# A hybrid encoder layer on two streams of tiles: the order of the steps taken from phase targets instead of a mixer lock

## The chip, the cores and the metric

The kernel runs on the 8 cores of one Trainium2 chip. Each core computes the whole layer for 4 of the 32 prompt sequences (2048 frames of 1024 values each) and for one sample sequence of 16 frames. There is no traffic between cores. The metric is the device time in microseconds of the slowest core.

## The reference

```python
D_MODEL, BATCH, SEQ, DEC_BATCH, DEC_SEQ = 1024, 32, 2048, 8, 16
D_SSM = D_CONV = 512      # 32 groups of 16 channels, 64 complex states each
CONV_WIDTH, D_FF = 31, 2816

def _swiglu(x, w1, w3, w2):
    return (jax.nn.silu(x @ w1) * (x @ w3)) @ w2

def _mixer(h, p, h0_re, h0_im, conv_buf):
    proj = h @ p['w_in']                     # 1024 -> 3584
    u, conv_a, conv_g, gate_s, gate_c = jnp.split(proj, ...)
    y_ssm, new_re, new_im = _s5(u, p, h0_re, h0_im)      # diagonal complex SSM, carried over time
    z = jax.nn.gelu(y_ssm)
    z = z * jax.nn.sigmoid(z @ p['ssm_glu_w'] + p['ssm_glu_b'])
    br_s = z @ p['ssm_out_w']
    v = conv_a * jax.nn.sigmoid(conv_g)
    vp = jnp.concatenate([conv_buf.astype(v.dtype), v], axis=1)
    new_buf = vp[:, vp.shape[1] - (CONV_WIDTH - 1):]
    c = lax.conv_general_dilated(vp, ...) + p['conv_dw_b']   # causal depthwise, 31 taps
    c = jax.nn.silu(_layernorm(c, p['conv_ln_g'], p['conv_ln_b']))
    br_c = c @ p['conv_out_w']
    mix = jax.nn.sigmoid(gate_s) * br_s + jax.nn.sigmoid(gate_c) * br_c
    return mix @ p['w_o'], new_re, new_im, new_buf

def _layer(x, p, h0_re, h0_im, conv_buf):
    x = x + 0.5 * _swiglu(_rmsnorm(x, p['ffn1_norm']), p['ffn1_w1'], p['ffn1_w3'], p['ffn1_w2'])
    m, new_re, new_im, new_buf = _mixer(_rmsnorm(x, p['mix_norm']), p, h0_re, h0_im, conv_buf)
    x = x + m
    x = x + 0.5 * _swiglu(_rmsnorm(x, p['ffn2_norm']), p['ffn2_w1'], p['ffn2_w3'], p['ffn2_w2'])
    return x, new_re, new_im, new_buf
# then a final RMSNorm; outputs: y, the SSM state and the last 30 rows of vp of every sequence
```

## The kernel before

A core's 16 prompt tiles (512 frames each) and its one 16-frame sample tile are dealt to two streams: stream 0 has 9 tiles, the sample one among them, and stream 1 has 8. A tile goes through norm, FFN1, norm, mixer, norm, FFN2, final norm. Each stream has its own x, h and g buffers, four PSUM banks taken in rotation, and a ring of five weight slabs of 512 KB at most; the weights are cast once from f32 to bf16 copies in DRAM (`cast`, on GpSimd's queue, up to CAST_AHEAD slabs ahead of the load), and every tile loads all slabs again through SyncE's queue. Set-up steps ("su") compute the state-space and convolution matrices and write them as slabs `ws`, `wt`, `wo2` and `cv`; stream 1 and the first mixer can't begin before all of them. One Python function, `make_plan`, puts the steps of both streams into one list before the program is built, and each engine's program follows that list in order, with semaphores between engines. It keeps a modelled time: a step adds its TensorE time, a "none" step makes its stream wait, the owner of the mixer lock goes first, and otherwise the stream that has had less TensorE time. The mixers share the buffers AB, XuT, XvT and MX, so only the owner of the lock runs one; they pass data through DRAM (`bu`, `bv`, `by`, `bc`) to change its layout.

Of the kernel before, what the change touches and what calls it, by code (L numbers as in the profile page):

```python
# [26 lines left out]
TP = 512  # L27
NSLOT = 5
SLOT_EL = 2048
CAST_AHEAD = 20  # L30
SETUP_STEPS = 40
# [41 lines left out]

def mixer_slabs():
    r = [("w_in", s) for s in range(6)]
    r += [("ws", q) for q in range(4)]
    r += [("w_in", s) for s in range(6, 14)]
    for q in range(4):
        r.append(("wt", q))
        if q % 2 == 0:  # L80
            r.append(("wo2", q // 2))
    r += [("cv", i) for i in range(10)]
    r += [("ssm_glu_w", 0)]
    for h in range(2):
        r += [("ssm_out_w", h), ("conv_out_w", h)]
    return r + [("w_o", s) for s in range(4)]
# [21 lines left out]
class Step:  # L108
# [3 lines left out]
    def __init__(self, name, tile, arg=None, pe=None, lat=None):  # L112
        self.name, self.tile, self.arg, self.pe, self.lat = name, tile, arg, pe, lat
# [5 lines left out]
def tile_steps(tl, c5, cs):  # L119

    T = tl.T
    c512 = c5 if T == TP else cs

    def norm(gi):
        yield Step("sq0" if gi == 0 else "none", tl, gi, lat=1.5)
        yield Step("elem", tl, gi, lat=2.0)
        for b in range(tl.nb):
            yield Step("tpose", tl, (gi, b), pe=8 * 0.06)
            yield Step("none", tl, lat=1.5)

    def acc(nm, nk, scale, gi):
        nkg = (nk + 3) // 4
        for h in range(2):
            for kg in range(nkg):
                kk = min(4, nk - 4 * kg)
                for b in range(tl.nb):
                    yield Step("acc", tl, (nm, nk, scale, gi, h, kg, nkg, kk, b), pe=kk * c5)

    def ffn(f):
        yield from norm(0 if f == "ffn1" else 2)  # L140
        for i in range(22):
            yield Step("up", tl, (f, i), pe=16 * c512)
        yield from acc(f + "_w2", 22, 0.5, 1 if f == "ffn1" else 3)
        yield Step("none", tl, lat=1.0)

    yield from ffn("ffn1")
    yield from norm(1)
    yield Step("lock", tl)
    if tl.first:
        yield Step("carry", tl)  # L150
    for pos in range(6):
        yield Step("proj", tl, pos, pe=16 * c512)
        if pos == 3 and T != TP:
            yield Step("none", tl, lat=6.0)
        if pos == 3:
            yield Step("xu", tl)
    yield Step("bv", tl, lat=2.0)
    yield Step("pre", tl)
    for q in range(4):
        yield Step("ws", tl, q, pe=16 * cs)  # L160
        yield Step("none", tl, lat=4.5)
    for pos in range(6, 14):
        yield Step("proj", tl, pos, pe=16 * c512)
    yield Step("ss", tl, pe=0.2)
    for q in range(4):
        yield Step("wt", tl, q, pe=24 * cs)
        yield Step("none", tl, lat=3.0)
        yield Step("by", tl, q)
    for j in range(10):
        yield Step("cv", tl, j, pe=16 * cs)  # L170
        yield Step("none", tl, lat=3.4 if j < 9 else 2.5)
    yield Step("ln", tl, pe=64 * cs)
    for q in range(4):
        yield Step("lnq", tl, q, lat=3.0)
    for m in range(4):
        yield Step("glu", tl, m, pe=4 * c512)
    yield Step("none", tl, lat=3.0)
    yield Step("bc", tl, lat=4.5)
    yield Step("cf", tl)
    if tl.last:  # L180
        yield Step("state", tl)
    yield Step("none", tl, lat=4.0)
    for j in range(8):
        yield Step("br", tl, j, pe=8 * c512)
    yield Step("unlock", tl)
    yield Step("none", tl, lat=1.5)
    yield from acc("w_o", 8, None, 2)
    yield Step("none", tl, lat=1.0)
    yield from ffn("ffn2")
    for b in range(tl.nb):  # L190
        yield Step("fin", tl, b, lat=2.5)
        if b:
            yield Step("out", tl, b - 1)
    yield Step("none", tl, lat=2.5)
    yield Step("out", tl, tl.nb - 1)
    yield Step("none", tl, lat=6.0 if tl.nxt is not None else 0.0)


class Plan:
# [49 lines left out]
    def add(self, st):  # L249
# [9 lines left out]
        elif nm == "tpose":  # L259
            gi, b = a  # L260
            self.bank(st, ("h", k, gi, b))
            if b + 2 < tl.nb:
                self.ft(st, ("tp", k, gi, b + 2))
        elif nm == "up":
# [6 lines left out]
            self.bank(st, ("silu", k, f, i))  # L271
            self.bank(st, ("g", k, f, i))
            self.ft(st, ("g", k, f, i))
            self.held[tl.s] = st.slots
        elif nm == "acc":
# [6 lines left out]
            if kg == 0 and b == 0:  # L282
                for b_ in range(tl.nb):
                    self.bank(st, ("xr", k, w, h, b_))
                self.acc_banks[tl.s] = st.banks
            st.banks = self.acc_banks[tl.s]
        elif nm == "carry":
            if tl.kind != "p":
                self.ft(st, ("ctp", k))
                self.bank(st, ("hvb", k))  # L290
        elif nm == "proj":
            self.slab(st, ("w_in", a), ("pj", k, a, 1))
            for i2 in range(2):
# [15 lines left out]
        elif nm == "ws":  # L309
            self.slab(st, ("ws", a), ("wsb", k, a))  # L310
            self.bank(st, ("xa", k, a))
            self.bank(st, ("xb", k, a))
        elif nm == "ss":
            self.bank(st, ("swp", k))
        elif nm == "wt":
            self.slab(st, ("wt", a), ("wt", k, a), a % 2)
            if a % 2 == 0:
                self.slab(st, ("wo2", a // 2), ("wt", k, a + 1), 1)
                self.held[tl.s] = st.slots
            else:  # L320
                st.slots.append(self.held[tl.s][1])
            self.bank(st, ("y", k, a))
        elif nm == "cv":
            self.slab(st, ("cv", a), ("cv", k, a))
            if a == 0:
                for q in range(4):
                    self.bank(st, ("cb", k, q))
                self.acc_banks[tl.s] = st.banks
            st.banks = self.acc_banks[tl.s]
        elif nm == "ln":  # L330
            self.bank(st, ("mean", k))
            self.bank(st, ("rstd0", k))
        elif nm == "glu":
# [5 lines left out]
            self.bank(st, ("gl", k, a))  # L339
            self.ft(st, ("z", k, a))  # L340
        elif nm == "state":
            self.bank(st, ("ncs", k))
            self.ft(st, ("onc", k))
            self.bank(st, ("sts", k))
            self.ft(st, ("ost", k))
        elif nm == "br":
# [11 lines left out]
        if nm == "lock":  # L358
            tl.m = self.nmix
            self.nmix += 1  # L360
        st.pool = self.ncast >= len(WQ)
        if nm != "none" or st.loads or st.casts:
            self.order.append(st)
# [5 lines left out]
def make_plan(n_seq, tiles_per_seq, do_sample):  # L369
# [13 lines left out]
    def steps_of(s):  # L383
        if s:
            yield Step("load", streams[s][0])
        yield Step("none", streams[s][0], lat=2.0)
        for tl in streams[s]:
            yield from tile_steps(tl, 0.216, 0.03)

    nset = [0]  # L390

    def setup():
        plan.add(Step("su", None, nset[0]))
        nset[0] += 1
# [7 lines left out]
    gens = [steps_of(0), steps_of(1)]  # L402
    now, ready, prog = 0.0, [0.0, 0.0], [0.0, 160.0]
    alive, want, owner, n = [True, True], [False, False], None, 0
    while alive[0] or alive[1] or nset[0] < SETUP_STEPS:
        live = nset[0] < SETUP_STEPS
        if live and ((n > 12 and n % 2 == 0) or want[0] or not alive[0]):
            setup()
            if want[0] or not alive[0]:
                continue  # L410
        n += 1
        live = nset[0] < SETUP_STEPS
        cands = [k for k in range(2) if alive[k] and not (want[k] and (owner is not None or live)) and not (k == 1 and live)]
        if not cands:
# [1291 lines left out]
```

## Time and profile before

| | before |
|---|---|
| median of 3 runs | 6748.49 us (6732.04 to 7571.87) |
| profiled execution, own time | 6749.87 us |
| its span, slowest core (5) | 6748.3 us |
| spans of the 8 cores | 6700.6 to 6748.3 us |
| TensorE (PE) busy | 5495.1 us, 81% |
| VectorE (DVE) busy | 2035.0 us, 30% |
| ScalarE (ACT) busy | 1642.3 us, 24% |
| GpSimd (POOL) busy | 765.0 us, 11% |
| DMA moved | 1180.19 MB, mean 175 GB/s |
| mean granted TensorE clock, cores | 0.911 to 0.916 |

The slowest core is profiled. Busy is the time in which an engine had at least one instruction in flight; what is missing to the span is idle time, 1253 us for TensorE. The granted clock is a share of full speed. L numbers are lines of the kernel before: L724 is the matmul of all projections from h (w1, w3, w_in, and the GLU and branch ones), L818 that of the accumulating projections (w2, w_o), L800 the transposes after a norm, L866 the convolution on slabs `cv`, L853 the products with slabs `wt` and `wo2`, L1302 the scaling of x by its norm.

### The profile page before, as it was taken

To read this page: it belongs to the slowest core of one execution; us is meant where nothing else is said; L and a number is where in the kernel's file an instruction comes from. 1 tells how busy PE (TensorE), PEld (TensorE's weight loads), DVE (VectorE), ACT (ScalarE), POOL (GpSimd) and SP (SyncE) were. 2 spreads that over 40 slices of the span, in tenths; PEclk is the share of its full clock that TensorE was granted. 3 is DMA by queue.
4 is the path that set the end of the run, shared out by engine and by line. 5 is a ranking of instruction groups with operands and counts; after the bars stand their busy time and mean duration, and the time that the engine had idled before them with its cause. 6 is when DMAs were issued, how large, how long until landed. Compare 5 with 4: busy or idle time off the path is not lost.

```text
span 6748.3 us, 92058 instructions; the slowest of 8 cores (6700.6 to 6748.3 us)
## 1 busy us (share of the span) xinstructions
PE 5495.1 (81%) x32165; PEld 2626.9 (39%) x32165; DVE 2035.0 (30%) x3483; ACT 1642.3 (24%) x2652; POOL 765.0 (11%) x1312
## 2 busy tenths in 40 slices
PE   5414887979798896979847887899889997999798
PEld 2202443434344343434423443444444443444344
DVE  3531423222222323232221224322333223323422
ACT  1111232132312222231311133222332223213221
POOL 1120011010111101011110002101111002101111
PEclk8757999989899998989968998999999999999999
DMA  9979565564746455464668665655665575456654
GB/s 151 152 143 174 172 186 160 163 187 149 198 145 183 158 175 175 153 195 149 200 184 211 200 184 175 192 166 170 189 197 173 165 222 161 167 176 177 191 193 133
DMA packets 723439, 1180.19 MB, mean 175 GB/s; under 512 B 353852, under 2 KB 453932, under 8 KB 722993
## 3 DMA queue, kind: packets, MB, share of 16 engines
q1 hardware_dynamic: 621313, 1080.99, 52.8%
q0 software_dynamic: 90592, 91.60, 8.4%
q8 instruction: 272, 4.46, 0.3%
q10 hardware_dynamic: 11088, 1.71, 0.2%
q14 instruction: 174, 1.43, 0.1%
HBM read 1134.06 MB, written 132.79 MB: 188 GB/s over the span
## 4 chain that ended last, share of the span: by engine, by line
PE 61%; DMA 14%; SPq 7%; DVE 5%; issue 5%; POOL 4%; ACT 3%; ACTq 0%; DVEq 0%; POOLq 0%
PE ps L724 40%; PE ps L818 19%; SPq L1546 5%; DMA ring<-scr_ffn_w 4%; DMA scr_ffn_w<-ffn_w 3%; DMA x<-xp 2%; PE ps L800 1%; POOL g L715 1%; SPq L1566 1%; DMA scr_w_in<-w_in 1%; POOL AB L707 1%; POOL AB L709 1%; DVE ft L1231 1%; ACT ft L1302 1%; DMA ring<-scr_cv 1%
## 5 line engine op out<-in xcount | busy, mean ns | idle before, releaser
L724 PE MATMUL ps<-h,ring 128*128 128x512 bf16 (+1 forms) x16592 | 3575.2, 373 | 391.1 <-DMA ring<-scr_ffn_w 134.3
L724 PEld LDWEIGHTS ps<-h,ring 128*128 128x128 bf16 x16592 | 1553.3, 99 | 2285.3 <-issue 579.8
L818 PE MATMUL ps<-ring,g 128*128 128x512 bf16 (+1 forms) x6760 | 1549.5, 385 | 76.0 <-DVE x L1107 36.9
L1097 DVE TENSOR_TENSOR g<-ft,ps 128x512 bf16<-128x512 f32 (+1 forms) x748 | 489.5, 657 | 2286.6 <-PE ps L724 1994.4
L818 PEld LDWEIGHTS ps<-ring,g 128*128 128x128 bf16 (+1 forms) x6760 | 655.0, 99 | 868.6 <-issue 137.9
L1330 ACT ACTIVATE ft<-ps 128x512 f32<-128x512 f32 (+1 forms) x748 | 424.6, 571 | 2223.3 <-PE ps L724 2149.2
L1295 ACT ACTIVATE junk<-x 128x1024 bf16<-128x1024 f32 (+1 forms) x260 | 274.7, 1056 | 1096.7 <-DVE x L1105 478.6
L800 PE MATMUL ps<-identb,ft 128*128 128x128 bf16 (+1 forms) x1560 | 142.6, 250 | 461.7 <-ACT ft L1302 324.8
L659 POOL TENSOR_SCALAR rs<-ss 128x1 f32<-128x1 f32 (+1 forms) x244 | 57.3, 235 | 2623.7 <-ACT junk L1295 2621.1
L1089 DVE TENSOR_TENSOR h<-ps,vcols 128x1024 bf16<-128x1024 bf16 (+1 forms) x195 | 230.8, 1206 | 319.9 <-PE ps L800 319.2
L800 PEld LDWEIGHTS ps<-identb,ft 128*128 128x128 bf16 (+1 forms) x1560 | 119.6, 113 | 499.8 <-issue 477.6
L1107 DVE SCALAR_TENSOR_TENSOR x<-ps,x 128x512 f32<-128x512 f32 (+1 forms) x260 | 165.1, 684 | 342.1 <-PE ps L818 341.8
L866 PE MATMUL ps<-MX,ring 128*128 128x64 bf16 (+1 forms) x2720 | 124.7, 203 | 162.3 <-DMA ring<-scr_cv 162.0
L1362 ACT ACTIVATE ft<-ps 128x512 f32<-128x512 f32 (+1 forms) x272 | 155.7, 573 | 384.3 <-PE ps L724 383.6
L1302 ACT ACTIVATE ft<-x,rs 128x1024 bf16<-128x1024 f32 (+1 forms) x195 | 215.9, 1142 | 97.9 <-PE ps L800 86.2
L707 POOL TENSOR_TENSOR AB<-AB,pcols 128x512 f32<-128x512 f32 (+1 forms) x64 | 67.3, 1051 | 1310.6 <-DVE AB L1216 1310.6
L715 POOL TENSOR_TENSOR g<-ft 128x512 bf16<-128x512 f32 (+1 forms) x128 | 153.5, 1199 | 456.1 <-DVE ft L1231 456.1
L866 PEld LDWEIGHTS ps<-MX,ring 128*128 128x128 bf16 x2720 | 115.6, 106 | 199.8 <-issue 174.8
L1365 ACT ACTIVATE g<-ft 128x512 bf16<-128x512 f32 (+1 forms) x272 | 165.1, 607 | 26.1 <-ACT ft L1362 1.1
L662 POOL TENSOR_TENSOR rs<-rs,mhalf 128x1 f32<-128x1 f32 (+1 forms) x244 | 154.0, 631 | 36.9 <-POOL rs L659 1.3
L1229 DVE TENSOR_TENSOR ft<-ps,g 128x512 f32<-128x512 f32 (+1 forms) x136 | 89.9, 661 | 189.6 <-POOL g L715 160.0
L724 PE MATMUL ps<-MX,ring 128*128 128x512 bf16 (+1 forms) x544 | 134.5, 369 | 12.2 <-DMA MX<-bc 12.2
(190 smaller groups left out, 2519.1 us busy)
## 6 DMA issues: line engine op xcount, KB each, us to landing
ring<-scr_ffn_w SPq DMA_DIRECT2D x1088, 512.0 KB, 4.9
ring<-scr_w_in SPq DMA_DIRECT2D x238, 512.0 KB, 5.0
ring<-scr_cv SPq DMA_DIRECT2D x170, 512.0 KB, 8.0
ring<-scr_wt SPq DMA_DIRECT2D x68, 512.0 KB, 4.0
ring<-scr_w_o SPq DMA_DIRECT2D x68, 512.0 KB, 4.8
x<-xp SPq DMA_DIRECT2D x128, 256.0 KB, 8.6
scr_ffn_w<-ffn_w POOLq DMA_DIRECT2D x64, 512.0 KB, 39.8
yp<-g POOLq DMA_DIRECT2D x128, 256.0 KB, 6.8
```

The lines of the kernel that those rows point to most:

```text
L715: e.tensor_tensor(gch(s, j, T), FT[s][:, fts[0][0], :T], FT[s][:, fts[1][0], :T], ALU.add).then_inc(*up(sem, ("mix", k, j)))
L724: i = e.matmul(out, lhsT=wsl[:, cols(k_)], rhs=rhs(k_), start=k_ == 0, stop=k_ == n - 1)
L800: x_ = e.transpose(bb[:, c * tb:(c + 1) * tb], fb[:tb, c * 128:(c + 1) * 128], identb[:tb, :tb])
L818: x_ = e.matmul(bk[:tb, :], lhsT=gch(s, kc, T)[:, b * tb:(b + 1) * tb], rhs=wl[:, c * 512:(c + 1) * 512], start=kc == 0, stop=kc == nk - 1)
L866: x_ = e.matmul(bk[:, gi * nT:(gi + 1) * nT], lhsT=wl[:, (mi % 16) * 128:(mi % 16 + 1) * 128], rhs=XvT(T)[:, g, 4 - m:4 - m + nT], start=m ...
L1089: e.tensor_tensor(h3[:, :, b * tb:(b + 1) * tb], bb[:, 0:8 * tb].rearrange("p (k t) -> p k t", k=8), gcols[:, gi, :].unsqueeze(2).to_broad ...
L1097: e.tensor_tensor(gch(s, i, T), FT[s][:, st.fts[0][0], :T], ps[st.banks[1][0]][:, :T], ALU.mult).then_inc(*up(dv, ("g", k, f, i)))
L1107: e.scalar_tensor_tensor(xs_, bk[:tb, :], scale, xs_, ALU.mult, ALU.add).then_inc(*up(dv, ("xr", k, wn, h, b)))
L1295: e.activation(junk[:tl.tb, :], X[tl.s][:tl.tb, b, :], AF.Square, accum_out=SQ[tl.s][:tl.tb, b:b + 1]).then_inc(*up(ac, ("sq", k, gi, b)))
L1302: e.activation(FT[tl.s][:, ft[0], :].bitcast(BF16)[:tl.tb, :], X[tl.s][:tl.tb, b, :], AF.Identity, scale=RS[tl.s][:tl.tb, b:b + 1]).then_i ...
L1330: e.activation(FT[s][:, ft, :T], ps[st.banks[0][0]][:, :T], AF.Silu).then_inc(*up(ac, ("silu", k, f, i)))
L1546: e.dma_start(out=dst(i), in_=src(i), allow_slow_non_contiguous=True).then_inc(*up(sem, key, 16))
```

## The change

The lock and the "none" steps go. Each step now names the steps that it needs, with a modelled latency, and has a target: a place on a common scale of phases. Phase 2t+s is for the mixer of stream s, tile t; the next phase of the same stream is for FFN2 of tile t, the output, and the load, FFN1 and norm of tile t+1. So one stream's mixer has the same phase as the other's two FFNs. The eight gate projections of the mixer (w_in slabs 6 to 13) were placed between the `ws` and the `wt` steps; they now come after the layer norm and share a narrow band of targets (0.482 to 0.512) at the middle of the phase, where the other stream's targets are near its change of tiles. Among the steps that are ready, those without TensorE work go first, then the one with the lowest target. Every PSUM bank is now named by the step and not taken in rotation, so the convolution uses one bank a quarter and not four at once; its 10 slabs become 12 smaller ones, `wo2` 2 become 4, and the gates pass through one f32 strip in the g buffer and not through FT. At the start, two set-up steps are put in for each "up" chunk and casts run 14 and not 20 slabs ahead.

```diff
-CAST_AHEAD = 20
-SETUP_STEPS = 40
+CAST_AHEAD = 14
+SETUP_STEPS = 41
...
+MIX = [("proj", 0), ("proj", 1), ("bu", None), ("proj", 2), ("proj", 3), ("xu", None), ("proj", 4), ("proj", 5), ("bv", None), ("pre", None),
+       ("ws", 0), ("xv", None), ("ws", 1), ("ws", 2), ("ws", 3), ("ss", None),
+       ("wt", 0), ("by", 0), ("wt", 1), ("by", 1), ("cv", (0, 0)), ("cv", (0, 1)), ("cv", (0, 2)),
+       ("wt", 2), ("by", 2), ("cv", (1, 0)), ("cv", (1, 1)), ("cv", (1, 2)),
+       ("wt", 3), ("by", 3), ("cv", (2, 0)), ("cv", (2, 1)), ("cv", (2, 2)), ("cv", (3, 0)), ("cv", (3, 1)), ("cv", (3, 2)),
+       ("yf", None), ("ln", None), ("lnq", 0), ("lnq", 1), ("lnq", 2), ("lnq", 3)]
+MIX += [("proj", g) for g in range(6, 14)]
+MIX += [("yd", None), ("bc", None), ("glu", 0), ("glu", 1), ("glu", 2), ("glu", 3), ("cf", None), ("state", None)] + [("br", j) for j in range(8)]
+CV_COLS = (16, 16, 8)
...
 def mixer_slabs():
...
+    r = []
+    for nm, a in MIX:
+        if nm == "proj":
+            r.append(("w_in", a))
+        elif nm == "ws":
+            r.append(("ws", a))
+        elif nm == "wt":
+            r += [("wt", a), ("wo2", a)]
+        elif nm == "cv":
+            r.append(("cv", 3 * a[0] + a[1]))
+        elif nm == "glu" and a == 0:
+            r.append(("ssm_glu_w", 0))
+        elif nm == "br" and a % 4 == 0:
+            r += [("ssm_out_w", a // 4), ("conv_out_w", a // 4)]
...
+        self.target = 0.0
+
+C512 = 0.216
+CSMALL = 0.031
+
+def norm_steps(tl, gi, before):
+
+    yield Step("elem" if gi else "sq0", tl, gi, needs=[before(0)])
+    if gi == 0:
+        yield Step("elem", tl, gi)
+    for b in range(tl.nb):
+        needs = [before(b)] + ([(("tpose", (gi, b - 2)), 2.0)] if b > 1 else [])
+        yield Step("tpose", tl, (gi, b), pe=8 * 0.06, needs=needs)
+
+def acc_steps(tl, nm, nk, scale, gi, needs):
+    nkg = (nk + 3) // 4
+    for h in range(2):
+        for kg in range(nkg):
+            kk = min(4, nk - 4 * kg)
+            for b in range(tl.nb):
+                yield Step("acc", tl, (nm, nk, scale, gi, h, kg, nkg, kk, b), pe=kk * C512, needs=needs)
+
+def ffn_steps(tl, f):
+    c = C512 if tl.T == TP else CSMALL
+    gi = 0 if f == "ffn1" else 2
+    for i in range(22):
+        yield Step("up", tl, (f, i), pe=16 * c, needs=[(("tpose", (gi, tl.nb - 1)), 2.0)])
+    yield from acc_steps(tl, f + "_w2", 22, 0.5, 1 if f == "ffn1" else 3, [(("up", (f, 21)), 2.0)])
+
+def last_acc(tl, nm, nk, scale, gi):
+    nkg = (nk + 3) // 4
+    return lambda b: (("acc", (nm, nk, scale, gi, 1, nkg - 1, nkg, nk - 4 * (nkg - 1), b)), 6.5)
+
+def head_steps(tl):
+
+    yield from norm_steps(tl, 0, lambda b: (("load", b), 16.0))
+    yield from ffn_steps(tl, "ffn1")
+    yield from norm_steps(tl, 1, last_acc(tl, "ffn1_w2", 22, 0.5, 1))
+
+def mixer_steps(tl):
+
+    c = C512 if tl.T == TP else CSMALL
+    s = CSMALL if tl.T == TP else 0.029
+    needs = {
+        "bu": [(("proj", 1), 2.0)], "xu": [(("bu", None), 4.0)], "bv": [(("proj", 5), 2.5)], "xv": [(("bv", None), 4.0)],
+        "ss": [(("ws", 3), 6.0)], "yf": [(("by", 3), 5.0)], "yd": [(("yf", None), 5.0)], "ln": [(("cv", (3, 2)), 3.5)],
+        "bc": [(("lnq", 3), 5.0)], "cf": [(("bc", None), 6.0)],
+    }
     if tl.first:
         yield Step("carry", tl)
...
+    for nm, a in MIX:
+        if nm == "state" and not tl.last:
+            continue
+        need, pe = needs.get(nm, []), 0.0
+        if nm == "proj":
+            need, pe = [(("tpose", (1, tl.nb - 1)), 2.0)], 16 * c
+        elif nm == "ws":
+            need, pe = [(("xu", None), 7.0), (("ws", a - 1), 5.0)], 16 * s
+        elif nm == "wt":
+            need, pe = [(("ws", a), 7.0), (("ss", None), 1.0)], 24 * s
+        elif nm == "by":
+            need = [(("wt", a), 1.5)]
+        elif nm == "cv":
+            need, pe = [(("xv", None), 8.0), (("by", a[0]), 5.0)], CV_COLS[a[1]] * s
+        elif nm == "ln":
+            pe = 64 * s
+        elif nm == "lnq":
+            need = [(("ln", None), 5.0 + 1.5 * a)]
+        elif nm == "glu":
+            need, pe = [(("yd", None), 6.5)], 4 * c
+        elif nm == "ss":
+            pe = 0.2
+        elif nm == "br":
+            need, pe = [(("cf", None), 5.0), (("glu", 3), 2.0)], 8 * c
+        yield Step(nm, tl, a, pe=pe, needs=need)
+    yield from acc_steps(tl, "w_o", 8, None, 2, [(("br", 7), 3.5)])
+    yield from norm_steps(tl, 2, last_acc(tl, "w_o", 8, None, 2))
+
+def tail_steps(tl):
+
+    yield from ffn_steps(tl, "ffn2")
     for b in range(tl.nb):
-        yield Step("fin", tl, b, lat=2.5)
+        yield Step("fin", tl, b, needs=[last_acc(tl, "ffn2_w2", 22, 0.5, 3)(b)])
         if b:
-            yield Step("out", tl, b - 1)
-    yield Step("none", tl, lat=2.5)
-    yield Step("out", tl, tl.nb - 1)
-    yield Step("none", tl, lat=6.0 if tl.nxt is not None else 0.0)
+            yield Step("out", tl, b - 1, needs=[(("fin", b - 1), 1.0)])
+    yield Step("out", tl, tl.nb - 1, needs=[(("fin", tl.nb - 1), 1.0)])
...
-    def bank(self, st, freed_by):
+
+    def bank(self, st, k, freed_by):
         s = st.tile.s
-        k = self.rot[s]
-        self.rot[s] = (k + 1) % 4
         st.banks.append((4 * s + k, self.bank_free.get((s, k))))
         self.bank_free[(s, k)] = freed_by
...
-            self.bank(st, ("silu", k, f, i))
-            self.bank(st, ("g", k, f, i))
+            self.bank(st, 2 * (i % 2), ("silu", k, f, i))
+            self.bank(st, 2 * (i % 2) + 1, ("g", k, f, i))
...
-                    self.bank(st, ("gt", k, m))
-                    self.ft(st, ("gate", k, m))
+                    self.bank(st, i2, ("gt", k, m))
...
+            self.slab(st, ("wt", a), ("wt", k, a))
+            self.slab(st, ("wo2", a), ("wt", k, a), 1)
+            self.bank(st, 3, ("y", k, a))
...
-            self.bank(st, ("f0", k, a))
-            self.bank(st, ("f1", k, a))
+            self.bank(st, 2 * (a % 2), ("f0", k, a))
+            self.bank(st, 2 * (a % 2) + 1, ("f1", k, a))
...
-    def steps_of(s):
-        if s:
-            yield Step("load", streams[s][0])
-        yield Step("none", streams[s][0], lat=2.0)
+    n_m = 0
+    for t in range(max(len(streams[0]), len(streams[1]))):
+        for s in range(2):
+            if t < len(streams[s]):
+                streams[s][t].m = n_m
+                n_m += 1
+
+    seqs = [[], []]
+
+    def phase(s, p, steps, span):
+        steps = list(steps)
+        total = sum(st.pe + 0.3 for st in steps)
+        at = 0.0
+        for st in steps:
+            st.target = p + span * at / total
+            at += st.pe + 0.3
+        seqs[s] += steps
+
+    for s in range(2):
+        tl0 = streams[s][0]
+        phase(s, s - 1, [Step("load", tl0, b) for b in range(tl0.nb)] + list(head_steps(tl0)), 1.0)
         for tl in streams[s]:
...
+            mix = list(mixer_steps(tl))
+            g0, g1 = [i for i, st in enumerate(mix) if st.name == "proj" and st.arg in (6, 13)]
+            p = 2 * tl.t + s
+            phase(s, p, mix[:g0], 0.46)
+            phase(s, p + 0.482, mix[g0:g1 + 1], 0.03)
+            phase(s, p + 0.52, mix[g1 + 1:], 0.42)
+            nxt = list(head_steps(tl.nxt)) if tl.nxt is not None else []
+            phase(s, 2 * tl.t + s + 1, list(tail_steps(tl)) + nxt, 1.0)
+
+    when = {}
+    n_up = 0
+    plan.add(Step("su", None, 0))
+    at, now, free_at = [0, 0], 0.0, [0.0, 0.0]
+    while at[0] < 4:
+        plan.add(seqs[0][at[0]])
+        when[(0, 0, "load", seqs[0][at[0]].arg)] = 0.0
+        at[0] += 1
+    plan.add(Step("su", None, 1))
+    nset = 2
     first = Step("casts", None)
     plan.cast_upto(first, 16)
     plan.add(first)
...
+
+    def ready(s):
+        st = seqs[s][at[s]]
+        r = 0.0
+        for (nm, arg), lat in st.needs:
+            r = max(r, when.get((s, st.tile.t, nm, arg), 0.0) + lat)
+        return r
+
+    while at[0] < len(seqs[0]) or at[1] < len(seqs[1]):
+        nxt = [s for s in range(2) if at[s] < len(seqs[s])]
+        st = min((seqs[s][at[s]] for s in nxt), key=lambda x: x.target)
+
+        if nset < min(SETUP_STEPS, 2 + 2 * n_up) or (nset < SETUP_STEPS and st.target >= 0.0):
+            plan.add(Step("su", None, nset))
+            nset += 1
             continue
-        rdy = [k for k in cands if ready[k] <= now + 1e-9]
-        if not rdy:
-            now = min(ready[k] for k in cands)
-            rdy = [k for k in cands if ready[k] <= now + 1e-9]
-        i = owner if owner in rdy else min(rdy, key=lambda k: prog[k])
-        if want[i]:
-            want[i], owner = False, i
+        rdy = {s: ready(s) for s in nxt if not (s == 1 and nset < SETUP_STEPS)}
+        ok = [s for s in rdy if rdy[s] <= now + 1e-9]
+        if not ok:
+            now = min(rdy.values())
             continue
...
+        s = min(ok, key=lambda x: (seqs[x][at[x]].pe > 0, seqs[x][at[x]].target))
+        st = seqs[s][at[s]]
+        at[s] += 1
+        plan.add(st)
+        now += st.pe
+        n_up += st.name == "up"
+        when[(s, st.tile.t, st.name, st.arg)] = now
+        if st.name == "out" and st.tile.nxt is not None:
+            n_ = st.tile.nxt
+            for b in ([st.arg] if st.tile.nb > 1 else range(n_.nb)):
+                when[(s, n_.t, "load", b)] = now
...
-                            ft, r_ = st.fts[i2]
-                            if r_ is not None:
-                                w.wait_ge(*done(r_))
-                            e.activation(FT[s][:, ft, :T], pa[:, :T], AF.Tanh, scale=0.5).then_inc(*up(ac, ("gt", k, m)))
+                            if m:
+                                w.wait_ge(*done(("gate", k, m - 1)))
+                            e.activation(gst(s)[:, :T], pa[:, :T], AF.Tanh, scale=0.5).then_inc(*up(ac, ("gt", k, m)))
                             w.wait_ge(*done(("gt", k, m)))
                             k_ = 0.25 if m < 8 else 0.5
-                            e.activation(gch(s, m, T), FT[s][:, ft, :T], AF.Copy, scale=k_, bias=k_).then_inc(*up(ac, ("gate", k, m)))
+                            e.activation(gch(s, m, T), gst(s)[:, :T], AF.Copy, scale=k_, bias=k_).then_inc(*up(ac, ("gate", k, m)))
                 elif nm == "wt":
                     w.wait_ge(*done(("wt", k, a)))
...
-                if nm == "ws" and a == 2:
+                if nm == "xv":
                     w.wait_ge(*done(("bv", k)))
                     if prev is not None:
-                        w.wait_ge(*done(("cv", prev, 9)))
+                        w.wait_ge(*done(("cv", prev, 3, 2)))
                     spread(lambda i: XvT(T)[16 * i:16 * i + 16, :, 4:4 + tl.nT], lambda i: pm("bv", T)[i], "xv", ("xv", k))
```

## Rows read from the trace of the kernel before

**Rows 1.** Stretches, core 5: length, PE, PEld, DVE, ACT, POOL busy, clock, DMA share, GB/s.

```profile
0.00:420.00 420.00, 170.86 (x702) 75.24 (x702) 163.70 (x406) 51.34 (x85) 67.14 (x104) 0.74 0.96 146
...
1050.00:3050.00 2000.00, 1715.56 (x9793) 822.63 (x9790) 587.95 (x914) 506.21 (x792) 223.80 (x376) 0.93 0.55 169
3300.00:4150.00 850.00, 625.15 (x4622) 311.41 (x4620) 208.91 (x426) 203.69 (x395) 89.46 (x173) 0.85 0.66 196
4350.00:6650.00 2300.00, 2078.34 (x11882) 987.32 (x11881) 710.69 (x1089) 617.95 (x964) 269.94 (x466) 0.97 0.57 178
```

**Rows 2.** Waits of PE from 1050 to 3050 us: total, times, longest.

```profile
PE ps L866 <- DMA ring<-scr_cv: 95.7, 20, 11.2
PE ps L800 <- ACT ft L1302: 75.9, 8, 18.7
PE ps L724 <- ACT ft L1330: 42.0, 20, 4.0
```

**Rows 3.** Waits of PE over the whole span: the wait for the first mixer.

```profile
PE ps L800 <- DVE nwt L634: 135.3, 2, 122.1
```

More of the change, by code:

```diff
@@ L108, with __init__ @@
 class Step:
-    def __init__(self, name, tile, arg=None, pe=None, lat=None):
-        self.name, self.tile, self.arg, self.pe, self.lat = name, tile, arg, pe, lat
+    def __init__(self, name, tile, arg=None, pe=0.0, needs=()):
+        self.name, self.tile, self.arg, self.pe, self.needs = name, tile, arg, pe, needs
         self.banks, self.fts, self.slots = [], [], []
@@ L116, in __init__ @@
         self.pool = True
[L119 to L148, printed above, removed]
+        self.target = 0.0
@@ L162, in tile_steps @@
[L162 to L176, printed above, removed]
@@ L310, in add @@
             self.slab(st, ("ws", a), ("wsb", k, a))
-            self.bank(st, ("xa", k, a))
-            self.bank(st, ("xb", k, a))
+            self.bank(st, 2, ("xa", k, a))
+            self.bank(st, 3, ("xb", k, a))
         elif nm == "ss":
-            self.bank(st, ("swp", k))
+            self.bank(st, 3, ("swp", k))
         elif nm == "wt":
[L316 to L322, printed above, removed]
+            self.slab(st, ("wt", a), ("wt", k, a))
+            self.slab(st, ("wo2", a), ("wt", k, a), 1)
+            self.bank(st, 3, ("y", k, a))
         elif nm == "cv":
[L324 to L327, printed above, removed]
+            q, j = a
+            self.slab(st, ("cv", 3 * q + j), ("cv", k, q, j))
+            if j == 0:
+                self.bank(st, 2, ("cb", k, q))
                 self.acc_banks[tl.s] = st.banks
@@ L353, in add @@
                 st.slots = self.held[tl.s]
-            self.bank(st, ("f0", k, a))
-            self.bank(st, ("f1", k, a))
+            self.bank(st, 2 * (a % 2), ("f0", k, a))
+            self.bank(st, 2 * (a % 2) + 1, ("f1", k, a))
             self.ft(st, ("mix", k, a))
             self.ft(st, ("mix", k, a))
-        if nm == "lock":
-            tl.m = self.nmix
-            self.nmix += 1
         st.pool = self.ncast >= len(WQ)
-        if nm != "none" or st.loads or st.casts:
-            self.order.append(st)
+        self.order.append(st)
     held = {}
@@ L521, in build_program @@
             slabs[(nm, i)] = (dr["scr_" + nm][i], slab_cols(sl), sl)
-    for nm, n_, cols in (("ws", 4, 1536), ("wt", 4, 2048), ("wo2", 2, 2048), ("cv", 10, 2048)):
+    for nm, n_, cols in (("ws", 4, 1536), ("wt", 4, 2048), ("wo2", 4, 1024), ("cv", 12, 2048)):
         dint("scr_" + nm, [n_, 128, cols])
         for i in range(n_):
-            slabs[(nm, i)] = (dr["scr_" + nm][i], cols, None)
+            slabs[(nm, i)] = (dr["scr_" + nm][i], CV_COLS[i % 3] * 128 if nm == "cv" else cols, None)
     dint("bu", [DS, TP]); dint("bv", [DS, TP]); dint("bc", [DS, TP]); dint("by", [DS, TP], F32)
@@ L715, in mix_add @@
             e.tensor_tensor(gch(s, j, T), FT[s][:, fts[0][0], :T], FT[s][:, fts[1][0], :T], ALU.add).then_inc(*up(sem, ("mix", k, j)))
-        mixers = [(st.tile.s, st.tile.t) for st in plan.order if st.name == "lock"]
+        mixers = [(tl.s, tl.t) for tl in sorted(streams[0] + streams[1], key=lambda x: x.m)]
         def tensor_program(e):
@@ L1137, in vector_program @@
                     halo_in(e, w, dv, tl, k)
+                elif nm == "wt" and a == 0 and gv and not tl.last:
+                    halo_out(e, w, dv, tl, k)
                 elif nm == "pre":
@@ L1450, in su @@
                     w.wait_ge(*done(("wo2_", 8)))
-                    for i in range(2):
+                    for i in range(4):
                         w.wait_ge(*done(("scr", "ws", i)))
-                        e.dma_start(out=slabs[("wo2", i)][0], in_=Wo2[:, 16 * i:16 * i + 16, :].rearrange("p g m -> p (g m)")).then_inc(*up(f"sw{i}", ("scr", "wo2", i), 16))
+                        e.dma_start(out=slabs[("wo2", i)][0], in_=Wo2[:, 8 * i:8 * i + 8, :].rearrange("p g m -> p (g m)")).then_inc(*up(f"sw{i}", ("scr", "wo2", i), 16))
                 elif a == 32:
@@ L1518, in gpsimd_program @@
                 elif nm == "ws":
-                    if a == 2 and not tl.last:
-                        halo_out(e, w, po, tl, k)
                     first_columns(e, w, po, tl, k, a)
@@ L1523, in gpsimd_program @@
                         fill_rho(e, w, po, tl, k, a + 2, ("scan", k, a))
+                elif nm == "wt" and a == 0 and not tl.last:
+                    halo_out(e, w, po, tl, k)
                 elif nm == "lnq":
@@ L1604, in sync_program @@
                     spread(lambda i: byq(T)[i, a], lambda i: b4[16 * i:16 * i + 16, a], f"by{a}", ("by", k, a))
-                elif nm == "cv" and a == 2:
+                elif nm == "yf":
                     for q in range(4):
```

177 lines of the change are left out of this document (49 added, 128 removed).

## Prediction

> TensorE sets the time: it is busy 5495 of 6748 us, and the work on it hardly changes, since the diff moves matmuls and removes none. What the order can win is its 1253 us of idle time and a little clock.
>
> In the steady stretches TensorE is busy 1716 of 2000 us and later 2078 of 2300 us [rows 1]; a tile takes about 400 us there, so it idles 57 us a tile in the first and 39 us in the second. The causes are bursts of the mixer: its small slabs arrive slower than they are used (convolution 96 us), and a changing stream has nothing beside it (transposes after a norm, 76 us) [rows 2]. DMA is only 0.55 busy on average [rows 1], so spreading the mixer over the other stream's two FFNs should remove most of the first, and the gate block, 128 matmuls or 28 us, should cover much of the second. I leave 20 us a tile: 284 us becomes 100, and 222 becomes 115. A new cost is in this: always only one stream is in its FFN, so waits for ScalarE, 42 us [rows 2], stay or grow.
>
> Around the sample tile 225 us are idle [rows 1]; slab traffic with little work for it remains, and I leave 130 us. At the start 249 of 420 us are idle with DMA at 0.96 [rows 1], and 122 us of it is one wait until set-up ends [rows 3]; earlier set-up steps behind fewer casts save about 100 us, no more, because the casts must still pass. The end costs 30 us more, since a single FFN2 stands alone there. The stretches between give some 50 us.
>
> Sum: idle falls by 184 + 107 + 95 + 100 + 50 - 30 = 506 us; a steadier clock adds about 40 us: 6748 - 546, about 6200 us.
>
> The strongest way to the other side: the model's latencies are wrong, and because each engine keeps the list's order, VectorE and ScalarE stand before a mixer step while the only FFN's PSUM banks wait; 0.7 us lost on each of some 700 up steps, with half of the gains, gives 6748 + 490 - 273, near 6970 us.
>
> I predict 6200 us, 8 in 10 between 6050 and 6440. Faster by over 2%: 0.90; within 2%: 0.06; slower: 0.04.

## The result and the profile after

| | before | after |
|---|---|---|
| executions compared | 6732.0 and 6748.5 us | 6922.5 and 6925.9 us |
| ratio after / before | | 1.0273, 95% interval 1.0218 to 1.0328 |
| span of the slowest core in the profile | 6748.3 us | 6920.9 us |
| TensorE busy / idle, that core | 5495 / 1253 us | 5527 / 1394 us |
| TensorE busy / idle, core 4, span 6919.4 us | | 5571 / 1348 us |

The change made the kernel 2.7% slower. In some executions the cores of one die, or of both, run at a lower granted clock and take up to some 12% longer; ratios and times here leave those out, and where a trace has one such die, a core of the other die is read.

The trace of the slowest core (6) lacks 581 of the 32165 matmul records, so its busy time is too low and its idle time too high. Core 4 took as long (6919.4 us) and has them all:

```profile
PE 5571.1 (81%) x32165; PEld 2662.2 (38%) x32165; DVE 2121.1 (31%) x3552; ACT 1652.6 (24%) x2652; POOL 805.7 (12%) x1301
```

The page of the kernel after, core 6, its first lines:

```profile
span 6920.9 us, 91842 instructions; the slowest of 8 cores (6886.9 to 6920.9 us)
PE 5527.0 (80%) x31584; PEld 2660.6 (38%) x32165; DVE 2120.5 (31%) x3552; ACT 1653.0 (24%) x2652; POOL 806.1 (12%) x1301
```

Stretches of the kernel after, core 6, to be held against [rows 1], with 0 to 650 and 650 to 1050 us (columns: stretch, its length, busy time of PE, PEld, DVE, ACT and POOL, granted clock, DMA share, GB/s):

```profile
0.00:650.00 650.00, 284.64 (x1462) 134.74 (x1488) 235.79 (x563) 85.61 (x141) 95.95 (x143) 0.76 0.99 164
650.00:1050.00 400.00, 291.48 (x1707) 141.24 (x1738) 141.92 (x322) 101.63 (x160) 29.23 (x41) 0.86 0.59 168
1050.00:3050.00 2000.00, 1707.31 (x9483) 819.85 (x9666) 606.20 (x886) 517.56 (x800) 236.32 (x377) 0.92 0.54 168
3300.00:4150.00 850.00, 641.37 (x4466) 317.63 (x4529) 211.41 (x422) 190.49 (x372) 89.26 (x165) 0.84 0.64 193
4350.00:6650.00 2300.00, 1969.49 (x10913) 944.04 (x11122) 702.60 (x1021) 596.23 (x927) 276.90 (x440) 0.92 0.55 169
```

From 1050 to 3050 us TensorE is busy 1707 us where it was 1716 [rows 1]: nothing was won. From 4350 to 6650 us it is busy 1969 us where it was 2078: 109 us were lost (88 us on core 4, where it is busy 1990 us). The idle time is now 57 to 59 us in every 400 us, 54 to 56 us on core 4: the rate of the worse of the two stretches before.

Waits of PE over the whole span, kernel after (L838 are the transposes after a norm, L762 the matmuls from h, L891 the products with `wt` and `wo2`, L903 the convolution; each line is total us, times, longest):

```profile
PE ps L838 <- ACT ft L1336: 269.0, 77, 39.4
PE ps L762 <- ACT g L1395: 267.0, 28, 19.4
PE ps L891 <- DMA ring<-scr_wo: 256.5, 34, 17.5
...
PE ps L903 <- DMA ring<-scr_cv: 114.3, 63, 11.6
...
PE ps L762 <- ACT ft L1364: 26.5, 6, 13.3
```

The lines of the kernel before that answer to them (L800, L866, L853 and L724 there):

```profile
PE ps L800 <- ACT ft L1302: 324.8, 50, 21.1
PE ps L866 <- DMA ring<-scr_cv: 162.0, 41, 11.2
...
PE ps L724 <- ACT ft L1330: 81.0, 40, 6.4
...
PE ps L853 <- DMA ring<-scr_wt: 45.7, 11, 11.7
...
PE ps L853 <- DMA ring<-scr_wo: 3.9, 2, 2.9
```

Two waits are new. The one on `ACT g L1395`, the gate's tanh that frees a PSUM bank, is 267 us, almost all of it once a tile (19.4 us at the longest). The one on the slabs `wo2` is 256 us where the `wt` products waited 50 us (45.7 and 3.9). Against them stand the wait for set-up [rows 3], which is gone, 56 us less on the transposes, 48 us less on the convolution, and 55 us less on the tanh of the up steps (L1330, now L1364).

What happens at the first gate is seen in ScalarE's timeline of one tile, kernel after (start, duration, engine and line, in brackets the idle time before and what ended it):

```profile
5133.66 0.63 ACT L1418 ACTIVATE MX<-AB 128x512 bf16<-128x512 f32 x1 [15.44 <-POOL AB L747]
...
5142.22 0.63 ACT L1418 ACTIVATE MX<-AB 128x512 bf16<-128x512 f32 x1 [5.65 <-POOL AB L747]
...
5150.16 0.63 ACT L1418 ACTIVATE MX<-AB 128x512 bf16<-128x512 f32 x1 [5.02 <-POOL AB L747]
5153.05 0.63 ACT L1418 ACTIVATE MX<-AB 128x512 bf16<-128x512 f32 x1 [2.27 <-POOL AB L747]
5153.59 0.58 ACT L1395 ACTIVATE g<-ps 128x512 f32<-128x512 f32 x1
```

L1418 is the activation of a quarter of the layer norm (step lnq). It stands four times ahead of the first gate's tanh L1395 in ScalarE's program, and each time waits for GpSimd's scaling. TensorE finished the sums for the norm at 5123.7 us (L913) and the last gate matmul that had a free bank at about 5135 us, and stood still until 5154.3:

```profile
5122.61 1.10 PE L913 MATMUL ps<-MX,Bd 128*128 128x64 bf16 x32
...
5131.32 3.62 PE L762 MATMUL ps<-h,ring 128*128 128x512 bf16 x15
5154.31 27.03 PE L762 MATMUL ps<-h,ring 128*128 128x512 bf16 x110 [19.38 <-ACT g L1395]
5188.86 2.05 PE L838 MATMUL ps<-identb,ft 128*128 128x128 bf16 x16 [7.52 <-ACT ft L1336]
```

So the chain from the sums to the last quarter took 30 us; the model of the order gives 5.0 + 1.5 x 3 = 9.5 us. The change did not make this chain long. The kernel before has it too: from 5028.7 to 5056.8 us, 28 us, and 27.4 to 28.1 us in ten of its 16 full tiles, with no gate behind it there:

```profile
5027.60 1.10 PE L881 MATMUL ps<-MX,Bd 128*128 128x64 bf16 x32
...
5056.13 0.63 ACT L1384 ACTIVATE MX<-AB 128x512 bf16<-128x512 f32 x1 [5.07 <-POOL AB L709]
```

About 10 of the 30 us are no work of the layer norm. Between the first and the second quarter, and again between the second and the third, GpSimd stands at the other stream's output norm (L697, L700), which waits for ScalarE's squares (L1329), 4.9 us each time:

```profile
5135.49 0.42 POOL L697 TENSOR_SCALAR rs<-ss 128x1 f32<-128x1 f32 x1 [1.98 <-ACT junk L1329]
...
5138.43 1.72 POOL L745 TENSOR_TENSOR AB<-AB,pcols 128x512 f32<-128x512 f32 x1
```

The slab wait is seen in SyncE's queue, earlier in the same tile:

```profile
5069.93 4.69 SPq L1581 DMA_DIRECT2D by<-AB  x8
...
5076.15 4.06 SPq L1581 DMA_DIRECT2D by<-AB  x8
...
5080.78 0.38 SPq L1601 DMA_DIRECT2D ring<-scr_wt  x1
5081.21 0.42 SPq L1601 DMA_DIRECT2D ring<-scr_wo  x1
```

The loads for the third `wt` step are issued behind two `by` steps of eight small DMAs each, 8.8 us of issuing. The last slab then took 5.8 us to land. PE waited 7.5 us for them, and 8.2 us for those of the fourth. The other two `by` steps of this tile took 3.8 and 4.9 us to issue.

### The profile page after: what moved, and what is told of

Same layout as the page of the kernel before. It is cut to its first block, busy times and chain, and to the rows that moved or that the text cites. A ratio compares the mean times of both kernels' runs of the same rounds, so it can differ in the third digit from the quotient of the medians.

```text
span 6920.9 us, 91842 instructions; the slowest of 8 cores (6886.9 to 6920.9 us)
## 1 busy us (share of the span) xinstructions
PE 5527.0 (80%) x31584; PEld 2660.6 (38%) x32165; DVE 2120.5 (31%) x3552; ACT 1653.0 (24%) x2652; POOL 806.1 (12%) x1301
## 4 chain that ended last, share of the span: by engine, by line
PE 68%; DMA 9%; SPq 6%; issue 5%; DVE 5%; ACT 3%; POOL 3%; ACTq 0%; DVEq 0%; POOLq 0%
PE ps L762 47%; PE ps L856 17%; SPq L1581 5%; DMA ring<-scr_wo 3%; DMA ring<-scr_ffn_w 2%; DMA ring<-scr_cv 2%; PE ps L838 1%; ACT junk L1329 1%; ACT ft L1336 1%; SPq L1601 1%; POOL AB L747 1%; POOL AB L745 1%; DVE g L965 1%; DVE h L1122 1%; POOL rs L700 1%
## 5 line engine op out<-in xcount | busy, mean ns | idle before, releaser
L762 PE MATMUL ps<-h,ring 128*128 128x512 bf16 (+1 forms) x16207 | 3553.1, 375 | 618.9 <-ACT g L1395 267.0
L762 PEld LDWEIGHTS ps<-h,ring 128*128 128x128 bf16 x16592 | 1575.7, 100 | 2518.3 <-issue 783.5
L1364 ACT ACTIVATE ft<-ps 128x512 f32<-128x512 f32 (+1 forms) x748 | 427.5, 572 | 2291.2 <-PE ps L762 2123.0
L1329 ACT ACTIVATE junk<-x 128x1024 bf16<-128x1024 f32 (+1 forms) x260 | 274.1, 1054 | 927.4 <-DVE x L1138 471.7
L838 PE MATMUL ps<-identb,ft 128*128 128x128 bf16 (+1 forms) x1560 | 147.4, 255 | 271.3 <-ACT ft L1336 269.0
L891 PE MATMUL ps<-MX,ring 128*128 128x64 bf16 (+1 forms) x544 | 70.9, 212 | 256.5 <-DMA ring<-scr_wo 256.5
L697 POOL TENSOR_SCALAR rs<-ss 128x1 f32<-128x1 f32 (+1 forms) x240 | 61.7, 257 | 1690.8 <-ACT junk L1329 1688.8
L838 PEld LDWEIGHTS ps<-identb,ft 128*128 128x128 bf16 (+1 forms) x1560 | 118.8, 114 | 321.2 <-issue 308.1
L738 POOL CAST AB<-S 128x8 bf16<-128x8 f32 x64 | 44.2, 691 | 1453.8 <-DVE AB L1199 1453.8
L903 PE MATMUL ps<-MX,ring 128*128 128x64 bf16 (+1 forms) x2720 | 108.5, 197 | 114.6 <-DMA ring<-scr_cv 114.3
L1395 ACT ACTIVATE g<-ps 128x512 f32<-128x512 f32 (+1 forms) x272 | 155.5, 572 | 127.2 <-PE ps L762 124.0
L1138 DVE TENSOR_TENSOR x<-x,ps 128x512 f32<-128x512 f32 x130 | 89.3, 687 | 307.8 <-PE ps L856 307.0
L1225 DVE TENSOR_TENSOR AB<-ps,pcols 128x512 f32<-128x512 f32 (+1 forms) x68 | 44.9, 660 | 444.8 <-PE ps L903 444.8
L1398 ACT ACTIVATE g<-g 128x512 bf16<-128x512 f32 (+1 forms) x272 | 164.6, 605 | 26.2 <-ACT g L1395 1.5
```

The lines of the kernel that those rows point to most:

```text
L762: i = e.matmul(out, lhsT=wsl[:, cols(k_)], rhs=rhs(k_), start=k_ == 0, stop=k_ == n - 1)
L838: x_ = e.transpose(bb[:, c * tb:(c + 1) * tb], fb[:tb, c * 128:(c + 1) * 128], identb[:tb, :tb])
L1329: e.activation(junk[:tl.tb, :], X[tl.s][:tl.tb, b, :], AF.Square, accum_out=SQ[tl.s][:tl.tb, b:b + 1]).then_inc(*up(ac, ("sq", k, gi, b)))
L1364: e.activation(FT[s][:, ft, :T], ps[st.banks[0][0]][:, :T], AF.Silu).then_inc(*up(ac, ("silu", k, f, i)))
L1395: e.activation(gst(s)[:, :T], pa[:, :T], AF.Tanh, scale=0.5).then_inc(*up(ac, ("gt", k, m)))
L1398: e.activation(gch(s, m, T), gst(s)[:, :T], AF.Copy, scale=k_, bias=k_).then_inc(*up(ac, ("gate", k, m)))
```

## The experiments

All are edits of the kernel after.

### Gate projections ahead of the layer norm's scaling (e1)

```diff
-       ("yf", None), ("ln", None), ("lnq", 0), ("lnq", 1), ("lnq", 2), ("lnq", 3)]
+       ("yf", None), ("ln", None)]
 MIX += [("proj", g) for g in range(6, 14)]
+MIX += [("lnq", 0), ("lnq", 1), ("lnq", 2), ("lnq", 3)]
 MIX += [("yd", None), ("bc", None), ("glu", 0), ...
```

> The changed kernel with one thing moved: the four steps that scale and activate the layer norm (lnq) come after the eight gate projections and not before them. Theory A: in the changed kernel PE stands still 19 us a tile (267 us in all, on the first gate's PSUM bank) because ScalarE's program has the four lnq steps ahead of the gate's tanh, and the layer norm chain over DVE and GpSimd takes about 30 us where the model of the order says 9.5 us. Then that wait falls below 30 us, the gate block no longer starts at a lower clock (3 us a tile), and the kernel takes about 6920 - 267 - 50 = 6600 us, near 6550 to 6680. Rival B: the 19 us only cover the other stream's change of tiles, which has to be waited for in any case; then the wait moves to the transposes (269 us becomes over 450 us) and the kernel stays at 6860 to 6950 us. Rival C (clock or contention): the wait stays where it is.

Measured: 6727.9, 6736.8 and 6818.3 us; ratio to the kernel before 0.9996 (0.9867 to 1.0125), a wide interval because of the third. PE's waits:

```profile
PE ps L839 <- ACT ft L1337: 316.4, 64, 22.0
...
PE ps L763 <- ACT g L1396: 32.0, 19, 4.4
```

The gate wait fell from 267 to 32 us and the kernel by 186 to 195 us in two of the three executions, so theory A holds; its time, 6550 to 6680, was too low. 47 us moved to the transposes (269 to 316), far from the more than 180 that rival B asked for. ScalarE's timeline shows where they come from:

```profile
5052.12 2.17 ACT L1337 ACTIVATE ft<-x,rs 128x1024 bf16<-128x1024 f32 x2
5055.55 0.63 ACT L1419 ACTIVATE MX<-AB 128x512 bf16<-128x512 f32 x1 [1.25 <-POOL AB L748]
...
5064.05 1.91 ACT L1407 ACTIVATE h<-AB 128x2048 bf16<-128x2048 f32 x1
5065.86 2.17 ACT L1337 ACTIVATE ft<-x,rs 128x1024 bf16<-128x1024 f32 x2
```

L1337 scales a block of x for the other stream's norm. In the changed kernel only the gelu (L1407 here) stood between its first and its second pair; now the four lnq activations (L1419) stand there too, and the second pair of transposes waits 11.7 us, where it had waited 3.3.

### All `wt` steps ahead of the convolution (e2)

```diff
-       ("wt", 0), ("by", 0), ("wt", 1), ("by", 1), ("cv", (0, 0)), ("cv", (0, 1)), ("cv", (0, 2)),
-       ("wt", 2), ("by", 2), ("cv", (1, 0)), ...
+       ("wt", 0), ("by", 0), ("wt", 1), ("by", 1), ("wt", 2), ("by", 2), ("wt", 3), ("by", 3),
+       ("cv", (0, 0)), ("cv", (0, 1)), ("cv", (0, 2)), ("cv", (1, 0)), ...
```

> The changed kernel with the four wt steps and their by steps all ahead of the twelve convolution steps, as the kernel before had them, and not interleaved quarter by quarter. PE waits 256 us for the wo2 slabs and 114 us for the cv slabs in the changed kernel. If the interleaving itself is the cause (each wt step needs a slot that the wt step before it has just freed, five slabs a quarter in a ring of five), the wo2 wait falls below 60 us, with the cv wait up to 160 us at most, and the kernel takes 6700 to 6800 us. If DMA bandwidth in this stretch is the cause, the sum of the two waits stays above 300 us and the time above 6850 us.

Measured, on the four cores of one die: spans of 6747.8 to 6801.2 us; there is no ratio to the kernel before. PE's waits on core 4, the longest of them:

```profile
PE ps L903 <- DMA ring<-scr_cv: 162.5, 78, 17.5
PE ps L891 <- DMA ring<-scr_wo: 132.1, 33, 9.2
```

The two waits sum to 295 us where they were 371. The time is at the edge of the first theory's range and the sum is just under the second one's bound, but the wait on `wo2` fell only to 132 us and not below 60. Nor are the slabs the whole gain: the waits on the transposes (269 to 223 us) and on the gate (267 to 240) fell too. So the interleaving seems a part of the cause, and its share is not settled.

### Slab loads issued ahead of the by step's small DMAs (e3)

```diff
+    def fetch(self, st, upto):      # the loading loop of slab(), called by slab() too
...
+        elif nm == "by":
+            self.fetch(st, self.cons[tl.s] + NSLOT - 1)
```

> The changed kernel, in which the slab loads that the next step would bring are issued at the head of the by step, ahead of its wait for y and its eight small DMAs, so only their place in SyncE's queue changes. If the queue's order is the cause (the eight issues of a by step take 3.8 to 4.7 us, and the next wt and wo2 loads stand behind one or two such groups), each of the late wt steps gains 4 to 8 us: the waits for wo2 and cv slabs fall from 370 us to about 150 to 220 us and the kernel takes 6700 to 6800 us. If bandwidth is the cause, the loads land no earlier: both waits stay near 370 us and the time within 20 us of 6920 us.

Measured: 6784.4 to 6792.2 us; ratio to the kernel before 1.0054 (1.0011 to 1.0098).

```profile
PE ps L768 <- ACT g L1401: 266.8, 26, 19.4
PE ps L897 <- DMA ring<-scr_wo: 164.8, 32, 13.7
...
PE ps L909 <- DMA ring<-scr_cv: 80.0, 52, 6.6
```

The waits for slabs fell from 371 to 245 us (126 us), the kernel by 130 to 138 us, and the gate wait stayed at 267. The loads move the same bytes, so at least a third of this wait was the place in SyncE's queue. It may be more: the edit takes away one of the two `by` steps that stood ahead of the third quarter's loads, and the other stays, as the rows of the next kernel show.

### Both moves (e4)

The edits of e1 and e3 together.

> Both moves together: the gate projections ahead of lnq, and the slab loads ahead of the by steps. If the two waits are separate losses on the one chain, the gains add: about 6920 - 300 - 180 = 6440 us, within 6350 to 6550, which is 3 to 6% below the kernel before. If they only hand the time to each other or to the change of tiles, the kernel stays above 6650 us.

Measured: 6605.5 and 6606.7 us; ratio to the kernel before 0.9785 (0.9742 to 0.9827). PE's waits on core 0, span 6599.7 us:

```profile
PE ps L845 <- ACT ft L1343: 316.6, 64, 22.3
PE ps L898 <- DMA ring<-scr_wo: 143.7, 33, 9.4
...
PE ps L769 <- ACT g L1402: 33.5, 24, 4.3
```

The gains nearly add: 317 us together against 195 and 138 alone, each by its fastest execution. That is less than the 480 us that the expectation summed, because it had both terms too high. With the two waits made smaller, the change is about 2% faster than the kernel before and not 2.7% slower. 228 us of waits for slabs remain. SyncE's queue shows a `by` step of 4.7 us still ahead of the third quarter's loads:

```profile
4864.55 4.70 SPq L1588 DMA_DIRECT2D by<-AB  x8
...
4869.78 0.44 SPq L1608 DMA_DIRECT2D ring<-scr_wo  x1
```

### No block: mixer targets spread evenly (e5)

```diff
-            phase(s, p, mix[:g0], 0.46)
-            phase(s, p + 0.482, mix[g0:g1 + 1], 0.03)
-            phase(s, p + 0.52, mix[g1 + 1:], 0.42)
+            phase(s, p, mix, 0.94)
```

> The changed kernel without its block: the gate projections keep their place in the mixer, but all mixer steps get evenly spread targets over 0.94 of the phase, so some gates run beside the other stream's w2 matmuls and three or four are left for its change of tiles. Theory A (the wait on the first gate comes from the layer norm's chain ahead of it in ScalarE's program, with nothing else left to run): the other stream's w2 matmuls now run during that chain, so the gate wait falls from 267 to under 80 us. What the prediction said of the block (it covers the change of tiles) then asks that the waits at the change of tiles, on the transposes and on the glu and branch products, rise from 269 us to over 420 us, and the time stays at 6800 to 7000 us. If the block covered nothing, the waits at the change of tiles stay under 320 us and the kernel takes 6620 to 6750 us.

Measured: 6708.8 and 6713.7 us; ratio to the kernel before 0.9945 (0.9921 to 0.9969). PE's waits on core 0, span 6699.5 us:

```profile
PE ps L835 <- ACT ft L1333: 180.9, 63, 23.0
...
PE ps L759 <- ACT g L1392: 70.5, 34, 13.5
PE ps L759 <- ACT h L1403: 58.3, 12, 5.1
```

With the lnq steps still ahead of the gates, the gate wait falls to 70 us, because the other stream's w2 matmuls run during the chain. The wait on the transposes does not rise; it falls from 269 to 181 us. The glu products now wait 58 us for the gelu (L1403). The block covered nothing on balance: without it the kernel is 209 to 214 us faster. The edit moves the targets of the other mixer steps too, so not all of this need be the block's; the fall of the gate wait is 197 us.

### The other stream's norm ahead of lnq (e6)

To e4 is added:

```diff
-            need = [(("ln", None), 5.0 + 1.5 * a)]
+            need = [(("ln", None), 5.0 + 1.5 * a), (("proj", 13), 3.0)]
```

> The kernel with both moves (gates ahead of lnq, slab loads ahead of by) and one more latency in the order's model: lnq waits also for 3.0 us behind the last gate projection, which puts the four transposes of the other stream's next tile ahead of lnq and gelu in every engine's program. In the kernel with the gates moved, PE waited 316 us for the transposes, 7.5 us a tile for the squares and norms and 11.7 us a tile because ScalarE ran four lnq steps, a table load and the gelu between two pairs of norm scalings. If steps without TensorE work that the order puts in front of the transposes are the cause, the second wait falls to about 3 us a tile, the sum to about 180 to 200 us, and the time from 6605 to about 6450 to 6520 us. If the chain of the new tile (load, squares, norm) sets it, the waits stay near 316 us and the time at 6590 to 6620 us; if the time is only handed on, the waits before the glu products grow by as much.

Measured: 6647.1 to 6668.8 us in six executions and 6738.4 us in a seventh; ratio to the kernel before 0.9885 (0.9848 to 0.9922).

```profile
PE ps L845 <- ACT ft L1343: 197.2, 53, 22.7
PE ps L769 <- ACT ft L1371: 143.9, 17, 13.3
```

The wait on the transposes fell to 197 us as the first theory said, and the kernel was not faster but, by the two ratios, 1% slower than e4. The last line is where it went: the tanh of the first up step (L1371) waits for lnq and gelu ahead of it in ScalarE's program, 144 us where it was 24. The time was handed on, and to the up steps, not to the glu products that the third theory named. These two lines balance; of the 41 us that the kernel lost to e4, 18 are a longer wait for VectorE's h (27.5 to 45.9 us), and the rest stays open.

## Why the prediction was wrong

**What was measured, and its main cause.** The changed kernel takes 6922.5 us, 2.7% more than before; 6200 us, some 8% less, was forecast, with 6440 as the upper bound. Two new waits of TensorE are the cause. One is 267 us: once a tile TensorE stands about 19 us before a gate projection, since the bank is freed by a tanh that ScalarE has behind four activations of the layer norm, and that norm takes 30 us. The other is on slabs for the state-space products: 256 us where it was 50. With the gate projections moved ahead of the layer norm's scaling the kernel took 6727.9 us and the first wait fell to 32 us; with only the slab loads issued ahead of eight small DMAs it took 6784.4 us and the slab waits fell by 126 us; with both it took 6605.5 us, 0.9785 (0.9742 to 0.9827) of the kernel before. These 317 us are more than the 173 us that the change lost: with the two waits made smaller it is a gain.

**TensorE sets the time: right.** By core 4, whose trace has every matmul, its busy time rose by 76 us and its idle time by 95 us, which is the whole difference of the spans (171 us).

**A steadier clock gives 40 us: wrong.** The granted clock fell from 0.911 to 0.916 on the cores to 0.895 to 0.899, and TensorE was busy 76 us longer with the same 32165 matmuls. With both moves its clock was 0.914 again and it was busy 5538 us, so some 33 of the 76 us went with the clock; why the other 43 us stayed is open.

**The gate block covers the change of tiles: wrong, and the largest error.** The prediction counted 128 matmuls, 28 us, as cover for the other stream's change of tiles. It looked at TensorE alone. The gates need ScalarE (two operations of 0.6 us for each 1.7 us of matmuls), and in ScalarE's program they stood behind the layer norm, a chain over VectorE, GpSimd and ScalarE that took 30 us where the order's model has 9.5. The other stream had finished its w2 matmuls, so nothing was left to run. The gates now also share two of the stream's four banks; with four, TensorE could have run 16 more matmuls, an estimated 3.6 us of the 19 by the time of the 16 before the pause, which was not tested. With the mixer's steps spread evenly and no block, the kernel took 6708.8 us, 214 us less, and the wait on the transposes fell from 269 to 181 us: the block cost more than it covered (other targets moved too; the gate wait alone fell by 197 us).

**Spreading the mixer ends the wait for small slabs: wrong.** The wait on convolution slabs fell from 162 to 114 us, but the one on the state-space slabs rose from 50 to 256 us. The prediction took the DMA's mean share of 0.55 as room. At least a third of the lateness was where the loads stood, not a lack of bandwidth: each step of state-space products has eight small DMAs behind it, 3.8 to 4.9 us of SyncE's time, and the next loads were behind one or two such groups. Moving the loads ahead of one group took away 126 of 371 us; one group still stands ahead of some loads. Putting all these products ahead of the convolution instead left 295 us. Neither settles the rest. A ring of five slabs, which one quarter (five slabs) now uses up, and the four slabs more in each tile may be reasons; they were not varied.

**A steady idle time of 20 us a tile: wrong by these two steps.** It is 54 to 59 us per 400 us, as in the worse stretch before (57) and above the better one (39). Even with both waits made smaller, TensorE waits 317 us for the transposes and 228 us for slabs.

**Waits for ScalarE in the feed-forward stay or grow: wrong, to the good.** With one stream's feed-forward at a time, the wait on the tanh of the up steps fell from 81 to 26 us.

**The start saves 100 us: wrong.** In the first 650 us TensorE idled 386 us before and 365 us after. The wait of 122 us for the end of set-up is gone, but the time went to other waits, among them, up to 1050 us, 102 us for feed-forward slabs (65 before) and 99 us for VectorE's g (35 before). DMA is 0.99 busy in these 650 us, and the casts of the weights alone take 8.3% of the span, 574 us of all 16 engines. That the casts bound the start is read from the traces and was not tested. The next 400 us idle 25 us more than before, so the start as a whole gave nothing. Around the sample tile (3300 to 4150 us) the idle time went from 225 to 209 us, where 130 were forecast. The stretches between, which were to give 50 us, idled 149 us where it was 117 (650 to 1050, 3050 to 3300 and 4150 to 4350 us). The end, which was to cost 30 us, idled 61 us in its last 420 us where it was 54.

**The strongest way to the other side named the right kind of cause, with too small a chance.** The prediction said there: the model's latencies are wrong, each engine keeps the list's order, and TensorE's banks wait while ScalarE stands before a mixer step; near 6970 us. The time came within 50 us of that by luck: the rival puts 490 us on the up steps of the feed-forward, which waited 26 us for ScalarE, and nothing on the gates or the slabs. It gave slower a chance of 0.04. What failed is the step before it. The latency of the layer norm could have been read in the trace before: from the sums to the last activation that chain took 28 us in ten of 16 full tiles, where the new order reckons with 9.5 us, and 30 us were measured after.

**Steps that cost TensorE nothing are not free.** The order puts every ready step without TensorE work first and counts no time for it. When the gates went ahead of the layer norm, its activations and a gelu landed between the two pairs of norm scalings of the other stream, and the second pair of transposes waited 11.7 us a tile, where it had waited 3.3. When the other stream's norm was put ahead of them by one more latency, the waits on the transposes fell by 119 us, the first up steps waited 120 us more, and the kernel took 6647.1 us instead of 6605.5. Within the 30 us of the layer norm itself, some 10 us were GpSimd's stops at the other stream's output norm. Each move handed the chain of the layer norm to whoever stood behind it. The Trainium skill says of this, in "PSUM — Partial Sum Buffer", section "Engine vs sequencer instructions": "ScalarE/VectorE/GpSimdE queues are strict FIFO." The traces agree: the gate's tanh started at 5153.6 us, right behind the fourth layer norm activation at 5153.1, though its bank had been full for about 20 us.

## What to carry to other kernels

When a list fixes the order for all engines, check it engine by engine: for each matmul group, ask what stands ahead of the instruction that frees its bank, and how long that takes in a trace. A block of matmuls covers a gap only if the engines that empty its banks are free in that gap. A mean DMA share says nothing of the order in one issuing queue; put the large loads ahead of the waits and the small transfers of the same step.

## What the runs showed of the hardware

The pause costs more than its length. Three stretches around the gate block of the changed kernel: the pause, and the first and second half of the block behind it.

```profile
5131.00:5154.00 23.00, 3.88 (x18) 1.57 (x16) 18.02 (x18) 7.22 (x13) 17.50 (x18) 0.68 0.18 66
5154.00:5168.00 14.00, 13.64 (x50) 5.62 (x52) 0.17 (x1) 8.47 (x15) 3.23 (x7) 0.79 0.95 271
5168.00:5182.00 14.00, 13.29 (x61) 5.88 (x60) 0.00 (x0) 9.99 (x17) 0.00 (x0) 1.00 0.97 270
```

The same 112 matmuls behind a short wait, in the kernel that also has the other stream's norm ahead of the layer norm's scaling:

```profile
4951.79 24.33 PE L769 MATMUL ps<-h,ring 128*128 128x512 bf16 x109 [2.27 <-ACT g L1402]
```

The granted clock had fallen in the pause and was 0.79 on average in the 14 us behind it, a mix of the two levels (1.2 and 2.4 GHz), then 1.00. The block's 112 matmuls (110 recorded) took 27.0 us behind the pause of 19.4 us, against 24.3 us behind one of 2.3 us, where the granted clock was 1.00: 2.7 us a tile. The Trainium skill, "TensorE: Matmul & The Clock Gate", section "What's actually happening", says that the half rate is the default state and that activity releases it; these rows agree.

Eight small DMAs of a `by` step (32 KB each) kept SyncE's queue for 3.8 to 4.9 us, more than one of them takes to land (2.7 us), and nearly as long as a 512 KB slab takes (4.6 us for the feed-forward ones). The Trainium skill, "DMA: Bandwidth & Descriptors", section "Issuing engines are not separate DMA queues", calls the time to initiate a DMA usually small beside the DMA itself. For one of these the trace agrees: most took 0.4 to 0.5 us to issue and 2.7 us to land. Eight in a row add up for the loads behind them.
